# Two transformer blocks on one core: weight slices split ahead of the gating, squares of x shared, sums added one step ahead

### Which function is being tuned?

```python
def rms_norm(x, g):                                   # in front of x @ w_in
    y = xf * lax.rsqrt(jnp.mean(xf * xf, axis=-1, keepdims=True) + EPS)
    return (y * g.astype(jnp.float32)).astype(x.dtype)
...
    o = gated_delta_rule_chunked(l2norm(heads(gq)), l2norm(heads(gk)), heads(gv), g, beta)
    o = rmsnorm(o, w_gdn_norm[l]) * jax.nn.silu(heads(gz).astype(f32))
    y_sb = stick_breaking_attention(sb_heads(sq), sb_heads(sk), sb_heads(sv))
    x = x + jnp.concatenate([y_sc, y_gdn, y_sb], axis=-1) @ w_mix_out[l]
...
def stick_breaking_attention(q, k, v):                # per block of 128 queries
        log_beta = jax.nn.log_sigmoid(z)
        log_one_minus = jnp.where(strict, jax.nn.log_sigmoid(-z), 0.0)
        tail = lax.cumsum(log_one_minus, axis=3, reverse=True) - log_one_minus
        A = jnp.where(strict, jnp.exp(log_beta + tail), 0.0)
```

### What does the change do?

In the first stage ScalarE's table is loaded ahead of its loads of the vector rows; ScalarE squares both tiles of the second pair and scales tile 3; VectorE's copies of the vector columns come behind its scaling of tile 2. In the reading stage GpSimd splits the first four slices of the next stage at the start, before the gating, and subtracts for the convolution's part ahead of the running sums' splits; the small tile `elast` moves to another address, as it lay in the last buffer of `w_lo`. VectorE's adds to the running sums from step 16 on come one step earlier, behind the caps of the step after.

```diff
@@ first_stage
+    DVE_SQUARES = (0, 2, 3)
...
         @block.scalar
         def _(act):
+            act.preload_act_table_set(LN_EXP)
             act.wait_ge(made, 1)
             for name in VECTORS:
...
-            act.preload_act_table_set(LN_EXP)
...
             def square_pair(j):
                 act.wait_ge(in_x[j], 16)
                 step(act.activation(junk_a[:, :], x_sb[:, 2 * j, :], ACT.Square, accum_out=ss[:, 2 * j:2 * j + 1]))
-                act.wait_ge(sq_d, j + 1)
+                if j == 1:
+                    step(act.activation(junk_a[:, :], x_sb[:, 3, :], ACT.Square, accum_out=ss[:, 3:4]))
+                else:
+                    act.wait_ge(sq_d, DVE_SQUARES.index(j) + 1)
...
             square_pair(1)
+            act.wait_ge(rdone, 2)
+            act.activation(scaled[:, 3, :], x_sb[:, 3, :], ACT.Identity, scale=rs[:, 3:4]).then_inc(scl, 1)
             act.wait_ge(cols_done, 3)
...
             def scale(j):
                 dve.wait_ge(rdone, j + 1)
-                for t in (2 * j, 2 * j + 1):
+                for t in (2 * j, 2 * j + 1) if j != 1 else (2,):
...
             square(0)
             scale(0)
-            square(1)
+            scale(1)
             dve.wait_ge(made, 5)
             dve.wait_ge(vec_turned, 1)
             dve.tensor_copy(m.cols[:, 0:ROWS1], m.psum[0][:, 0:ROWS1]).then_inc(cols_done, 1)
...
-            scale(1)
@@ read_stage
+            split_first(m, pool, m.slices)
             for c in range(NT):
                 pool.wait_ge(rs_done, 2 * c + 2)
...
+            pool.wait_ge(gated, NT)
+            for k in range(2):
+                pool.wait_ge(sc_hi, k + 1)
+                pool.tensor_tensor(m.xt_lo[:, k, :], sc[:, k, :], m.xt_hi[:, k, :].bitcast(F32), ALU.subtract)
             for p in range(SPLIT_FROM, L):
...
-            pool.wait_ge(gated, NT)
-            pool.wait_ge(weighed, QUIET)
-            for k in range(2):
-                pool.wait_ge(sc_hi, k + 1)
-                pool.tensor_tensor(m.xt_lo[:, k, :], sc[:, k, :], m.xt_hi[:, k, :].bitcast(F32), ALU.subtract)
-            split_first(m, pool, m.slices)
...
             for p in range(L):
                 if p + 2 < L:
-                    add_later(p)
+                    if p < SPLIT_FROM:
+                        add_later(p)
                     cap(p + 2)
+                    if SPLIT_FROM <= p + 1 < L - 2:
+                        add_later(p + 1)
@@ program
-            "elast": m.at("elast", [P, HG, NT], 118.75)}
+            "elast": m.at("elast", [P, HG, NT], 206.75)}
```

More of the change, by code:

```diff
@@ L432, in square @@
                 if j:
-                    dve.wait_ge(sq_d, j)
+                    dve.wait_ge(sq_d, DVE_SQUARES.index(j))
                 x = x_sb[:, 2 * j + 1, :]
@@ L2398, in read_stage @@
     LAG = 4
-    QUIET = 28
     def units(p):
```

### Where does the old version spend its time?

How to read it: one execution, slowest core, us unless ns; L and a number is a source line. 1 busy time by engine, 2 the same in 40 slices (tenths; PEclk the granted TensorE clock), 3 DMA queues, 4 the chain that set the end, 5 groups by cost and what they waited for, 6 DMA issues and landing times. The chain is left out here.

```text
span 2711.5 us, 36716 instructions
## 1 busy us (share of the span) xinstructions
PE 2616.8 (97%) x13899; PEld 2088.2 (77%) x13899; DVE 1233.5 (45%) x1717; ACT 668.6 (25%) x1317; POOL 1186.3 (44%) x946
## 2 busy tenths in 40 slices
PE   7999889999999999999999978998999999999998
PEld 6787458888888888887888767844888888888877
DVE  3233543323333333344634056565235555555568
ACT  3200761200000000024232245464131111111123
POOL 4342144244444444443555342418425555555553
PEclk9999999999999999999999989999999999999999
DMA  3111103111111111122111000002111111111112
GB/s 130 47 48 43 48 17 109 32 47 51 50 46 46 50 50 48 51 82 78 40 51 47 20 2 2 17 1 80 60 32 47 50 46 50 46 50 46 50 54 78
DMA packets 91024, 131.73 MB, mean 49 GB/s; under 512 B 9269, under 2 KB 57632, under 8 KB 90920
## 3 DMA queue, kind: packets, MB, share of 16 engines
q1 hardware_dynamic: 88288, 121.76, 14.7%
q10 hardware_dynamic: 2632, 8.51, 0.8%
HBM read 121.82 MB, written 8.42 MB: 48 GB/s over the span
## 5 line engine op out<-in xcount | busy, mean ns | idle before, releaser
L115 POOL TENSOR_TENSOR w_hi<-w_raw,zero 128x512 fp32r<-128x512 f32 x320 | 380.0, 1188 | 995.1 <-PE bank L1095 450.5
L1093 PE MATMUL bank<-xt_hi,w_hi 128*128 128x512 f32 x1232 | 479.5, 389 | 0.8 <-DVE x_sb L1326 0.8
L1095 PE MATMUL bank<-xt_hi,w_lo 128*128 128x512 f32 x1232 | 479.4, 389 | 0.0
L1094 PE MATMUL bank<-xt_lo,w_hi 128*128 128x512 f32 x1232 | 479.4, 389 | 0.0
L117 POOL TENSOR_TENSOR w_lo<-w_raw,w_hi 128x512 fp32r<-128x512 f32 x320 | 464.6, 1452 | 25.1
L1430 DVE TENSOR_TENSOR x_sb<-bank,x_sb 128x512 f32<-128x512 f32 x320 | 221.2, 691 | 203.5 <-PE bank L1129 203.2
L1093 PEld LDWEIGHTS bank<-xt_hi,w_hi 128*128 128x128 f32 x1232 | 231.2, 188 | 49.2 <-DVE x_sb L1326 1.2
L1095 PEld LDWEIGHTS bank<-xt_hi,w_lo 128*128 128x128 f32 x1232 | 231.2, 188 | 48.1
L1094 PEld LDWEIGHTS bank<-xt_lo,w_hi 128*128 128x128 f32 x1232 | 231.2, 188 | 48.0
L1388 DVE COPY hidden_raw<-bank 128x512 f32<-128x512 f32 x44 | 30.4, 692 | 326.0 <-PE bank L1095 326.0
L178 PE MATMUL bank<-xt_hi,w_hi 128*128 128x512 f32 x448 | 174.6, 390 | 0.0
(11 more groups left out here) (541 smaller groups left out, 4807.8 us busy)
## 6 DMA issues: line engine op xcount, KB each, us to landing
w_raw<-in_w_gate_up_dram SPq DMA_DIRECT2D x88, 256.0 KB, 3.1
w_raw<-in_w_ffn_up_dram SPq DMA_DIRECT2D x88, 256.0 KB, 3.0
w_raw<-in_w_mix_in_dram SPq DMA_DIRECT2D x56, 256.0 KB, 2.7
w_raw<-in_w_down_dram SPq DMA_DIRECT2D x44, 256.0 KB, 2.6
w_raw<-in_w_ffn_down_dram SPq DMA_DIRECT2D x44, 256.0 KB, 2.6
w_raw<-in_w_in_dram SPq DMA_DIRECT2D x40, 256.0 KB, 2.7
x_sb<-in_x_dram SPq DMA_DIRECT2D x4, 1024.0 KB, 8.3
gate_rows<-gate_sums SPq DMA_DIRECT2D x8, 512.0 KB, 5.5
```

The lines of the kernel that those rows point to most:

```text
L115: pool.tensor_tensor(m.w_hi[:, u, :], m.w_raw[:, u, :], zeros, ALU.add).then_inc(m.hi_done, 1)
L1093: pe.matmul(m.psum[b][:, :], u_hi[:, col], m.xt_hi[:, k, tok], start=k == 0, stop=False)
L1094: pe.matmul(m.psum[b][:, :], u_hi[:, col], m.xt_lo[:, k, tok], start=False, stop=False)
L1095: mm = pe.matmul(m.psum[b][:, :], u_lo[:, col], m.xt_hi[:, k, tok], start=False, stop=k == KD - 1)
```

### How fast was the old version?

| what | us |
| --- | --- |
| time, median of 3 runs | 2711.11 |
| profiled execution, its own time | 2713.51 |
| its span in the profile | 2711.5 |
| TensorE busy | 2616.8 (97%) |
| VectorE busy | 1233.5 (45%) |
| ScalarE busy | 668.6 (25%) |
| GpSimd busy | 1186.3 (44%) |
| mean of one 128x512 product of the MLP (L1093) | 0.389 |
| vector rows landed, first product that reads them | 11.63 |
| first product of the first projection | 20.55 |

### Did it help?

The edit hardly moved the run time (-0.18%).

The changed kernel took 2707.74 us (median of 22 runs, 2703.9 to 2710.11) beside 2712.22 us of the kernel before in the same comparison (22 runs, 2709.6 to 2714.72): a ratio of 0.9982, 95% interval 0.9976 to 0.9988, which is 4.9 us of 2712.22, give or take 1.6 (the two medians themselves lie 4.5 us apart). A second comparison of the same two gave 0.9977, 0.9968 to 0.9986. The profiled execution's span fell from 2711.5 to 2705.4 us, by 6.1 us.

The account below looks back on a forecast made before the run. The prediction took TensorE to carry the kernel, so changes count only where it waits. Start 3.1, stage end 4.7, clock 1.0 and adds 0.5, less 1.0 for VectorE's copies, gave 8.3 us: 2711.1 to 2702.8 us, range 2699 to 2707.5.

Parts of the forecast that it names:

- the end of the reading stage: GpSimd's last slice split delays the next stage's products; with splits before the gating they begin about 1878.45 us: 4.7 us saved.
- The start: First stage: TensorE's first turn of x at about 13.3 us instead of 16.37, rows up to 0.5 us later: 3.1 us saved.
- The saving handed on nearly whole: Whole kernel: where TensorE waits, time saved passes on nearly whole, because the stages behind are bound by its products.
- The adds: Late reading steps: behind the caps, adds fill VectorE's wait for ScalarE but still meet GpSimd's splits: 0.5 us in five steps.
- The clock behind the shorter wait: Next stage's first products: a shorter TensorE wait may save part of the low clock after it, taken as 1 us.
- The subtraction among the first steps: Early reading steps: the rest of GpSimd's work, 4.7 us, falls on VectorE's first small copies: 1 us lost.
- the sum: Whole kernel: 3.1 + 4.7 + 1.0 + 0.5 - 1.0 = 8.3 us saved.

### Why was the prediction partly right?

The forecast was 8.3 us faster, 2702.8 us, in a range of 2699 to 2707.5. Measured were 4.9 us, give or take 1.6, at a median of 2707.74 us beside 2712.22: the direction held, and the size was too large by 3.4 us. The median stands 0.2 us above the range; taken from the forecast's own base of 2711.1 us, 4.9 us less is 2706.2 and inside it. The chance of 0.78 went to a gain of over 0.2%; the measured 0.18%, with an interval from 0.12 to 0.24%, falls just short of that bound and doesn't settle it.

**The cause of the gain.** At the end of the reading stage, GpSimd's split of the next stage's first four slices was the last work, and TensorE stood still for 8.27 us ahead of the first product. With the splits before the gating the wait was 3.50 us: 4.8 us saved, where 4.7 were forecast. It is the largest part, and the same 4.8 us stand in all four traces that have the splits moved and the wait left empty. With the splits and the subtraction moved and nothing else the time fell by 2.1 us, in an interval of 4.6 faster to 0.3 slower; the moved subtraction took 1.6 us back.

**The start (forecast 3.1 us): held where it acts.** TensorE's first turn of x came at 13.12 us, 3.25 us earlier, where about 13.3 was forecast; the vector rows landed 0.83 us later than before, not up to 0.5. The first product came 4.07 us earlier; 0.5 us of that was lost again at the last pair of x, for which TensorE now waits 0.7 us. Five traces keep 3.2 to 3.4 us at 395 us. With this part alone the time fell by 1.4 us, in an interval of 3.5 faster to 1.4 slower.

**The saving handed on nearly whole (the forecast's premise): this did not show.** Of the start's 3.3 us the four traces with the changed program up to there had 1.1, 0.0, 1.0 and 1.4 us left at 1740 us, ahead of the reading stage. Two stretches of low granted clock took 1.6 us each: at 1690 to 1708 us in two of the four, and at 1727 to 1733 us in three of them, where the granted clock was 0.79 and not 1.00 as in the fourth. The start alone kept 4.2 us, and a kernel with nothing but the adds moved, later on, also lost 1.6 us on the way. So losses of this size come without the change; whether the change adds to them is open.

**The adds (forecast 0.5 us): the step held.** A step shrank from 5.75 to 5.49 us and the eight late steps together by 0.8 us, the same in five traces. The adds fill VectorE's idle time, but two of them stretch from 2.13 to 3.17 us beside GpSimd's splits. With the adds alone the time fell by 1.4 us, in an interval of 3.5 faster to 1.4 slower.

**The clock behind the shorter wait (forecast 1.0 us saved): this step failed.** In the trace of the changed kernel, with 3.50 us of waiting, the products behind it started 0.43 us apart for 6.1 us, against 5.2 us behind the wait of 8.27: nothing was saved, and 0.4 us lost. In three more traces with the wait of 3.5 us it was 6.1, 3.0 and 3.7 us, a loss of 0.4 and gains of 1.1 and 0.8; with the adds alone, behind a wait of 7.29 us, it was 3.8 us and a gain of 0.7. So how long the products stay slow varied from run to run, and these runs don't tie it to the length of the wait. With the 3.50 us filled by idle products the spacing was 0.23 us from the second product on at a granted clock of 1.00, and the kernel took 2705.12 us beside 2713.37, a ratio of 0.9971 against 0.9977 for the changed kernel in the same comparison. So the remaining wait still costs the clock. The Trainium skill, page "TensorE: Matmul & The Clock Gate", part 1, says that the low level is the default, that activity releases it, and that how many products run slow varies from run to run. The 6.1 and 3.0 us of the same kernel agree.

**The subtraction among the first steps (forecast 1.0 us lost): right in kind, too small.** Two copies of 0.36 us became 2.88 us, and TensorE waited 4.3 us for the softplus there instead of 2.7: 1.6 us. The forecast said only that GpSimd's work would fall on VectorE's copies; the runs put that at 1.6 us: over these steps three traces with the early subtraction gained 0.1 us on the kernel before, and one without it, at the same granted clock of 0.93, gained 1.6. With the subtraction alone put back behind the splits of the running sums the wait was 2.7 us again, and the kernel took 2704.47 us, 3.3 less than the changed one in another comparison, with overlapping intervals, or 1.8 to 2.4 less among runs of equal clock. GpSimd has room for it there: it ended 5.6 us before VectorE.

**What the sum lacked.** With these sizes, and the clock behind the wait put at nothing, it is 3.3 + 4.8 + 0.8 - 1.6 + 0 = 7.3 us. The trace of the changed kernel shows 6.1, the times 4.9. Between 7.3 and 6.1 lie the stretches of low clock: 0.6 us lost at 406 us, 1.6 us at 1690 to 1705, where the granted clock from 1696 to 1708 us was 0.76 against 0.95 of the kernel before, and 0.4 us behind the last wait; a gain of 1.7 us among the early steps, where it was the kernel before whose clock was low (0.86 against 0.93), set most of it off; the rest is in small steps. The last 1.2 us, between trace and median, are within the interval and stay unassigned; whether the change makes the low stretches longer on average isn't settled by these runs.

### What carries over to other kernels?

When work is moved off the end of a stage, ask what the engine at the new place shares with the ones beside it: here 4.7 us of GpSimd's work was free among the last steps and cost 1.6 us among the first, where VectorE's copies feed TensorE's chain. For a shorter wait of TensorE count its difference (4.8 us here, in every trace); the clock behind it gave anything from 0.4 us lost to 1.1 gained, and was sure only when the wait was filled. And a gain of a few microseconds is better located by the start of the same instruction in two traces than by medians that scatter by as much; but take several traces of each kernel, as a single lead moved by up to 2 us in places that no edit touched.

### What did the runs show of the hardware?

- The time of one kernel goes with the mean granted clock of the run: the 22 runs of the changed kernel went from 2703.9 us at 0.993 to 2710.11 at 0.989. For the kernel before, medians fell from 2713.5 at 0.990 to 2712.05 at 0.991, and were 2712.09 at 0.992.
- The low level comes in stretches that lie differently in runs of one kernel: in one trace 16 products took 2.05 us at a granted clock of 1.00, in the next 3.33 us at 0.79. Behind a wait of 3.5 us the products stayed slow for 3.0 to 6.1 us, behind one of 7.3 us for 3.8.
- A group of two 128x128 copies of VectorE that takes 0.36 us took 2.88 us when it was issued beside a GpSimd subtraction of 128x1024 elements, and ended with it.
- Eleven products whose result nobody reads, in a wait of 3.5 us, brought the next stage's products from 0.43 to 0.23 us apart and the granted clock there (1879 to 1884 us) from 0.62 to 1.00.
